# The key-selection mask of sparse decode attention: repeated over the heads by DMA and added on VectorE, where a matmul put it into PSUM

### What does this kernel compute?

```python
causal = jnp.arange(L, dtype=jnp.int32)[None, :] <= qpos[:, None]
score = jnp.where(causal[None], score, jnp.finfo(f32).min)
_, idx = lax.top_k(score, topk)                       # 256 keys for each token
...
k_sel, v_sel = gather_kv(idx)
...
logits = jnp.einsum('btkgd,btskd->btkgs', qg, k_sel.astype(f32)) * (HEAD_DIM ** -0.5)
logits = jnp.where(valid[:, :, None, None, :], logits, -jnp.inf)
prob = jax.nn.softmax(logits, axis=-1)
out = jnp.einsum('btkgs,btskd->btkgd', prob, v_sel.astype(f32))
```

### What does the change do?

The matmuls with `rep` go, and the constant with them. After the selection GpSimd writes `score` to a DRAM buffer, waits for it, and then a DMA for each piece reads its 8 rows 16 times into one of two SBUF buffers of 128x1088, one of them the place of `score` itself. VectorE adds the buffer to the logits in PSUM and leaves the sum in `prob` in SBUF; the maximum and the exponential read `prob`. TensorE may start the next piece's logits once the sum is there, and no longer waits for the exponential. In VectorE's order the scaling (`sa_p`) now follows the maximum (`sa_l`) at once. Several semaphores are merged to make room for new ones.

```diff
@@ vector_order @@
-        elif what in ("pa_t", "pa_v", "sa_l", "sa_p", "sa_v"):
+        elif what == "sa_l":
+            out += [(what, i), ("sa_p", i)] + held
+            held = []
+        elif what == "sa_p":
+            pass
+        elif what in ("pa_t", "pa_v", "sa_v"):
             out += [(what, i)] + held
             held = []
@@ buffers @@
+        mask_spill = nc.dram_tensor("mask_spill", [NS, KEYS], F32, kind="Internal").ap()
+        masks = [arena[:, k_at:k_at + KEYS], score]
@@ GpSimd @@
+            def mask(b):
+                if b >= 2:
+                    pool.wait_ge(sa_lg, b - 1)
+                src = mask_spill[TS * b:TS * (b + 1), :].rearrange("(o t) k -> o t k", o=1).broadcast_to((NH, TS, KEYS))
+                pool.dma_start(masks[b % 2], src).then_inc(mask_in[b % 2], 16)
+
+            pool.wait_ge(sbias_ready, 2)
+            pool.wait_ge(pa_lmm, 8)
+            pool.dma_start(mask_spill, score[0:NS, :]).then_inc(mask_out, 16)
+            pool.wait_ge(mask_out, 16)
+            mask(0)
+            mask(1)
             keys(1, 0)
             keys(1, 1)
             for b in range(1, NB):
                 if b < NB - 1:
                     keys(b + 1, 0)
+                    mask(b + 1)
                 values(b)
@@ TensorE, sa_l @@
-                    pe.wait_ge(sa_exp, b)
+                    pe.wait_ge(sa_lg, b)
                 for c in range(3):
                     w = 512 if c < 2 else NS
-                    mm(bank(5 + c, w), C("rep")[0:NS, P * b:P * (b + 1)], score[0:NS, 512 * c:512 * c + w],
-                       start=True, stop=False)
                     for j in range(2):
-                        last = mm(bank(5 + c, w), qz[:, j, b, :], KT[:, j, 512 * c:512 * c + w], start=False,
+                        last = mm(bank(5 + c, w), qz[:, j, b, :], KT[:, j, 512 * c:512 * c + w], start=(j == 0),
                                   stop=(j == 1))
@@ ScalarE, sa_l @@
                 act.wait_ge(sa_nb, b + 1)
-                if b:
-                    act.wait_ge(sa_pmm, b)
-                else:
-                    act.wait_ge(pa_tmm, 8)
-                logits = psum[:, 5:8, :].rearrange("p a b -> p (a b)")[:, 0:KEYS]
-                nc.scalar.activation(prob[:], logits, ACT.Exp, bias=small[:, 17:18], scale=QK_SCALE,
+                nc.scalar.activation(prob[:], prob[:], ACT.Exp, bias=small[:, 17:18], scale=QK_SCALE,
                                      accum_out=small[:, 18:19]).then_inc(sa_exp, 1)
@@ VectorE, sa_l @@
                 dve.wait_ge(sa_lmm, b + 1)
+                dve.wait_ge(mask_in[b % 2], 16 * (b // 2 + 1))
                 if b:
-                    dve.wait_ge(sa_exp, b)
+                    dve.wait_ge(sa_pmm, b)
+                else:
+                    dve.wait_ge(pa_tmm, 8)
                 logits = psum[:, 5:8, :].rearrange("p a b -> p (a b)")[:, 0:KEYS]
-                link(v.tensor_reduce(small[:, 16:17], logits, AX_X, ALU.max))
+                v.tensor_tensor(prob[:], logits, masks[b % 2], ALU.add).then_inc(sa_lg, 1)
+                dve.wait_ge(sa_lg, b + 1)
+                link(v.tensor_reduce(small[:, 16:17], prob[:], AX_X, ALU.max))
                 v.tensor_scalar(small[:, 17:18], small[:, 16:17], -QK_SCALE, None, ALU.mult).then_inc(sa_nb, 1)
```

More of the change, by code:

```diff
@@ L103, in constants @@
     nkb = np.where(nk > 0, 0.0, FMIN).astype(np.float32)
[L104 to L107, removed]
     iota = np.tile(np.arange(1, P + 1, dtype=np.float32), (P, 1))
@@ L112, in constants @@
              ("utri", utri), ("iota", iota), ("tri", tri), ("trib", trib), ("e8", e8), ("mpair", mpair.reshape(P, -1)),
-             ("nk", nk), ("nkb", nkb), ("rep", rep.reshape(P, -1)), ("row_of", row_of), ("row_in", row_in)]
+             ("nk", nk), ("nkb", nkb), ("row_of", row_of), ("row_in", row_in)]
     at, n = {}, 0
@@ L396, in build_program @@
         n_const = sum(w for _, w in const_at.values())
-        const = take(n_const)
+        const = take(n_const + 1024)
         def C(name):
@@ L428, in build_program @@
         qT = take(8 * T).rearrange("p (k t) -> p k t", k=8)
+        k_at = top[0]
         kT = take(2 * T).rearrange("p (k t) -> p k t", k=2)
@@ L530, in build_program @@
         states_out = sem("states_out")
-        pages_in, rows_ready = sem("pages_in"), sem("page_rows_ready")
+        rows_ready = sem("page_rows_ready")
         kx_in = [sem("index_keys_in_0"), sem("index_keys_in_1")]
         k_in = [sem("keys_in_0"), sem("keys_in_1")]
-        v_in, spill_out, spill_in, proj_in, outs_out = (sem(n) for n in (
-            "values_in", "spill_out", "spill_in", "proj_in", "outs_out"))
+        v_in, spill_out, loads_in, outs_out = (sem(n) for n in (
+            "values_in", "spill_out", "spills_and_proj_in", "outs_out"))
+        mask_out = sem("mask_out")
+        mask_in = [sem("mask_in_0"), sem("mask_in_1")]
         zeroed, pre_t, pre_cp, xt_mm, xt_cp, p_cp = (sem(n) for n in (
@@ L554, in build_program @@
             "pa_out"))
-        sa_tmm, sa_kcp, sa_lmm, sa_nb, sa_exp, sa_prob, sa_pmm, sa_pT, sa_vmm, sa_out = (sem(n) for n in (
-            "sa_keys_transposed", "sa_keys_copied", "sa_logits", "sa_max", "sa_exp", "sa_prob", "sa_transposed",
+        sa_tmm, sa_kcp, sa_lmm, sa_lg, sa_nb, sa_exp, sa_prob, sa_pmm, sa_pT, sa_vmm, sa_out = (sem(n) for n in (
+            "sa_keys_transposed", "sa_keys_copied", "sa_logits", "sa_masked", "sa_max", "sa_exp", "sa_prob", "sa_transposed",
             "sa_probT", "sa_pv", "sa_out"))
@@ L565, in build_program, with pass_sems @@
             "group_counted", "router_done"))
-        def pass_sems(w):
-            return {n: sem(f"{w}_{n}") for n in (
+        def pass_sems(w, *own):
+            return {n: sem(f"{w}_{n}") for n in own + (
                 "used", "select", "st_mm", "st_cp", "hg_mm", "hg_cp", "silu", "hid", "tr", "hT", "oa", "ob",
-                "sc_mm", "sc_add", "places", "gates", "split", "high", "hg_hi", "hT_hi")}
-        main, extra = pass_sems("main"), pass_sems("extra")
+                "sc_mm", "sc_add", "split", "high", "hg_hi", "hT_hi")}
+        main, extra = pass_sems("main"), pass_sems("extra", "places", "gates")
         ple_g, ple_sg, ple_y, ple_t, ple_o = (sem(n) for n in (
@@ L820, in second_pe @@
                 sum_sq(2, k)
-            pe.wait_ge(proj_in, 16)
+            pe.wait_ge(loads_in, 48)
             def back(j):
@@ L1305, in second_sp @@
                     sp.wait_ge(ss_mm, 3 * KD)
-                    sp.dma_start(proj, A["w_ple_proj"][0].rearrange("(k p) n -> p k n", p=P)).then_inc(proj_in, 16)
+                    sp.dma_start(proj, A["w_ple_proj"][0].rearrange("(k p) n -> p k n", p=P)).then_inc(loads_in, 16)
             for q in range(4):
@@ L1324, in _ @@
             sp.dma_start(pages[:], A["page_table"].rearrange("(o b) g -> o (b g)", o=1).broadcast_to((P, NB * NPG))
-                         ).then_inc(pages_in, 16)
+                         ).then_inc(vecs_in, 16)
             rows = [("ln1", V_LN1, 16), ("ln2", V_LN2, 16), ("ln3", V_LN3, 16), ("conv_b", V_CB, 8), ("b_a", V_BA, 8),
@@ L1362, in _ @@
                 weight(n)
-            sp.dma_start(const[:, head:], A["consts"][:, head:]).then_inc(consts_in, 16)
+            sp.dma_start(const[:, head:n_const], A["consts"][:, head:]).then_inc(consts_in, 16)
             sp.wait_ge(zeroed, 1)
@@ L1407, in _ @@
                     sp.wait_ge(sa_vmm, NB)
-                    sp.dma_start(back, branch_spill.rearrange("p (k t) -> p k t", k=KD + GSPILL)).then_inc(spill_in, 16)
-                    sp.dma_start(XT, x_spill.rearrange("p (k t) -> p k t", k=KD)).then_inc(spill_in, 16)
+                    sp.dma_start(back, branch_spill.rearrange("p (k t) -> p k t", k=KD + GSPILL)).then_inc(loads_in, 16)
+                    sp.dma_start(XT, x_spill.rearrange("p (k t) -> p k t", k=KD)).then_inc(loads_in, 16)
             sp.wait_ge(tail_cp, 2)
@@ L1516, in _ @@
                     sum_sq(0, k - 2)
-            pe.wait_ge(vecs_in, 16 * 14)
+            pe.wait_ge(vecs_in, 16 * 15)
             nc.tensor.transpose(bank(2)[:, 0:NV], vec_raw[0:NV, :], ident[0:NV, 0:NV]).then_inc(pre_t, 1)
@@ L2040, in page_row_numbers @@
             def page_row_numbers():
-                dve.wait_ge(pages_in, 16)
+                dve.wait_ge(vecs_in, 16 * 15)
                 dve.wait_ge(consts_in, 32)
@@ L2375, in evac @@
                     if i == 0:
-                        dve.wait_ge(spill_in, 32)
+                        dve.wait_ge(loads_in, 32)
                     gate = back[:, KD + i, :] if i < GSPILL else sgm[:, i % 4, :]
```

### What does the profiler show before the change?

How to read it: one execution, slowest core, us unless ns; L and a number is a source line. 1 busy time by engine, 2 the same in 40 slices (tenths; PEclk the granted TensorE clock), 3 DMA queues, 4 the chain that set the end, 5 groups by cost and what they waited for, 6 DMA issues and landing times.

```text
span 1955.0 us, 23219 instructions
## 1 busy us (share of the span) xinstructions
PE 1816.6 (93%) x9628; PEld 1526.7 (78%) x9628; DVE 1154.0 (59%) x1373; ACT 880.4 (45%) x982; POOL 118.4 (6%) x75
## 2 busy tenths in 40 slices
PE   5999889747999999999999899999999999996998
PEld 3899768746877778997897777887887788884898
DVE  4985547897862222323442536886886788885533
ACT  3333355344443435321223235775665666663322
POOL 0100004231320010000000000000000000000000
PEclk9999889878999999999999579999999999999999
DMA  7443433322454354473555237997998899995540
GB/s 221 130 130 99 124 86 89 84 86 65 122 173 140 135 175 147 123 276 120 169 151 169 70 119 241 362 367 257 341 341 290 293 335 342 350 320 148 148 114 27
DMA packets 385912, 365.51 MB, mean 187 GB/s; under 512 B 18388, under 2 KB 361476, under 8 KB 383688
## 3 DMA queue, kind: packets, MB, share of 16 engines
q1 hardware_dynamic: 381704, 345.07, 56.7%
q0 software_dynamic: 4096, 18.88, 2.7%
HBM read 353.19 MB, written 10.72 MB: 186 GB/s over the span
## 4 chain that ended last, share of the span: by engine, by line
PE 83%; DVE 11%; ACT 3%; issue 2%; DMA 1%; POOL 0%; DVEq 0%; SPq 0%; ACTq 0%
PE psum L1577 22%; PE psum L770 18%; PE psum L783 9%; PE psum L1564 7%; PE psum L844 6%; PE psum L732 4%; PE psum L1742 2%; PE psum L1505 2%; PE psum L753 2%; PE psum L1764 1%; PE psum L616 1%; PE psum L1739 1%; PE psum L837 1%; DVE weights_low L2095 1%; DVE arena L2239 1%
## 5 line engine op out<-in xcount | busy, mean ns | idle before, releaser
L1001 DVE TENSOR_TENSOR weights_low<-arena,weights_high 128x2048 fp32r<-128x2048 f32 x192 | 439.7, 2292 | 103.1 <-ACT weights_high L870 102.9
L1577 PE MATMUL psum<-input_high,weights_high 128*128 128x320 f32 x1264 | 406.7, 322 | 47.9 <-ACT arena L1886 25.5
L870 ACT ACTIVATE weights_high<-arena 128x2048 fp32r<-128x2048 f32 x192 | 367.6, 1915 | 108.1 <-PE psum L783 58.3
L1577 PE MATMUL psum<-input_low,weights_high 128*128 128x320 f32 x1264 | 396.1, 313 | 0.0
L1577 PE MATMUL psum<-input_high,weights_low 128*128 128x320 f32 x1264 | 395.7, 313 | 0.0
L1577 PEld LDWEIGHTS psum<-input_high,weights_high 128*128 128x128 f32 x1264 | 243.0, 192 | 65.2 <-ACT arena L1886 30.7
L1577 PEld LDWEIGHTS psum<-input_low,weights_high 128*128 128x128 f32 x1264 | 243.5, 193 | 1.1
L1577 PEld LDWEIGHTS psum<-input_high,weights_low 128*128 128x128 f32 x1264 | 242.6, 192 | 0.1
L2095 DVE TENSOR_TENSOR weights_low<-arena,weights_high 128x1024 fp32r<-128x1024 f32 x128 | 150.9, 1221 | 112.3 <-ACT weights_high L1823 112.3
L770 PE MATMUL psum<-weights_high,gathered_high 128*128 128x512 f32 x512 | 213.6, 417 | 0.0
L1823 ACT ACTIVATE weights_high<-arena 128x1024 fp32r<-128x1024 f32 x162 | 162.0, 1051 | 93.6 <-PE psum L1577 64.2
(11 more groups left out here) (312 smaller groups left out, 2385.1 us busy)
## 6 DMA issues: line engine op xcount, KB each, us to landing
arena<-in_w SPq DMA_DIRECT2D x384, 512.0 KB, 5.6
arena<-in_w_in SPq DMA_DIRECT2D x64, 1024.0 KB, 5.6
arena<-in_w_out SPq DMA_DIRECT2D x16, 1024.0 KB, 5.9
arena<-in_w_ple_gate SPq DMA_DIRECT2D x16, 1024.0 KB, 6.2
arena<-in_w_br_rnn SPq DMA_DIRECT2D x8, 1024.0 KB, 5.3
arena<-in_w_br_attn SPq DMA_DIRECT2D x8, 1024.0 KB, 5.2
branch_spill<-arena SPq DMA_DIRECT2D x14, 320.0 KB, 6.6
arena<-branch_spill SPq DMA_DIRECT2D x1, 4480.0 KB, 16.7
```

The lines of the kernel that those rows point to most:

```text
L870: nc.scalar.activation(stage[m % STG][0][:], mslots[m % MRING], ACT.Identity).then_inc(s["high"], 1)
L1001: v.tensor_tensor(lo[:], mslots[m % MRING], hi[:].bitcast(F32), ALU.subtract).then_inc(s["split"], 1)
L1577: last = mm(acc[0:m, 0:T], x[:, P * k:P * k + m], y[:], start=(k == 0 and n == 0), stop=(k == KD - 1 and n == 2))
```

### How long did it take before?

| what | value |
|---|---|
| time, median of 3 runs | 1957.49 us (1956.63 to 1961.32) |
| the profiled execution: its time, its span | 1956.76 us, 1955.0 us |
| busy over the span: TensorE, VectorE, ScalarE, GpSimd | 93%, 59%, 45%, 6% |
| the eight pieces of the sample's attention | about 564 to 800 us |
| VectorE's maximum over 128x1088 of PSUM (L2284), x8 | 1292 ns each |
| ScalarE's exponential of 128x1088 (L1989), x8 | 1171 ns each |
| VectorE's scaling of 128x1088 (L2290), x8 | 786 ns each |
| TensorE without work ahead of the transposes of the probabilities (L1754), 560 to 810 us | 3.4 us in 3 waits |

### Faster or slower?

Change in run time: -1.3%.

The kernel after took 1933.45 us (median of 4 runs, 1932.11 to 1933.95), the kernel before 1959.4 us in the same comparison (4 runs, 1956.63 to 1963.3). The ratio is 0.9865, with a 95% interval from 0.9845 to 0.9885, so about 26 us less. The profiled executions, with spans of 1955.0 us before and 1931.8 us after (1956.76 and 1933.95 us as executions), differ by less, 23.2 us: that execution of before was one of its quicker ones (a later median of 25 runs was 1958.35 us), and that of after the slowest of its four.

What follows compares the result with a forecast made beforehand. The prediction took TensorE to bound the kernel where the change acts. 1957.5 - 19.7 us, with shorter waits set against later splitting and held evictions at zero, gave 1937.8 us, stated as 1938.0, range 1931.0 to 1947.0.

Steps and rivals of the forecast that it cites:

- TensorE sets the pace there: In the 30 us from 610 us TensorE is busy for all 30.00 us, so what leaves its queue leaves the time.
- The forecast's first term: Three mask matmuls leave TensorE's queue in each piece: 2.46 us a piece, 19.7 us over eight.
- The longer softmax chain: Chain to the probabilities grows by VectorE's 1.29 us add, to about 5.3 us; TensorE has 9 us of work and wait ahead.
- the new order of VectorE: Scaling no longer behind weight splitting: about 1 to 2 us of 3.4 us waits go, set against later splitting and evictions.
- The held evictions: A held eviction may make TensorE wait some tenths of a us in a piece; netted to zero with the shorter waits.
- The mask is asked for a piece ahead, so it is hidden: Each piece's mask load, 0.56 MB, takes 2.7 us at 203 GB/s and adds no time.

### Why the forecast held, and what in it missed

**The main cause.** The change takes the matmuls that repeated the mask out of TensorE's queue, in a stretch where TensorE hardly rests: the logits of a piece fell from 6.79 to 3.82 us, 2.97 us, eight times, 23.8 us. With the mask matmuls alone left out of the kernel before, and nothing in their place, the stretch from the first piece's logits to the last piece's value matmuls shrank by 24.4 us. With the whole change it shrank by 26.15 us (from 227.11 to 200.96), and the median of all executions by 26 us.

**The reading that TensorE sets the pace there** was right. From 560 to 800 us TensorE was busy for 28.12 to 30.00 us of every 30 us in the kernel before, at a granted clock of 1.00, and what was taken off its queue came off the stretch: 23.8 us of logits gone and 24.4 us of the stretch.

**The forecast's first term was too small.** It took the cost of the mask matmuls from their own starts, twice 1.05 us and 0.36 us, 2.46 us a piece and 19.7 us in all. Their removal measured 2.97 us. Those matmuls read 64 partitions, their neighbours 128, and TensorE pays about 0.19 us whenever the count changes, on the way in as well as out. The starts of a mask matmul hold 0.19 us of its two changes (1.05 us, and 0.86 us where nothing changes); the other 0.19 us are hidden in its neighbours, where the two matmuls of queries and keys over 512 keys took 1.91 us and not 1.72 us. Two kernels show it. With the mask matmul widened to 128 partitions a piece's logits took 5.76 us, and the stretch was 8.8 us shorter, although twice as many rows were read. With the same matmuls grouped, two changes in place of six, the logits took 6.01 us. Hence of the 23.8 us some 8 us were the price of the changes, and about 15.5 us the columns themselves.

**The longer softmax chain and the new order of VectorE, in which the scaling follows the maximum at once, were set against each other at zero.** The chain was sized rightly: the added pass took 1.29 us, and the probabilities were ready 2.6 us ahead of TensorE. But the new order was worth more than the 1 to 2 us it was given. Alone in the kernel before it shortened the stretch by 4.6 us (all 5.1 us of idle weight loads ahead of the probabilities' transposes went). And it was what took the added pass out of these waits: with the whole change but the old order, the weight loads there were idle for 13.2 us, each of the six waits 1.35 us longer than before the change (8.1 us in all, and a lower clock behind one of them cost 1.6 us more), the stretch took 214.05 us in place of 200.96, and the kernel 1944.54 us. Half of the gain in the stretch would have been lost with the old order.

**The held evictions** were expected to stop TensorE for some tenths of a microsecond in each piece. They did so twice in eight pieces, 0.71 us each time by the starts of the matmuls (0.96 us of idle weight loads), only in the two pieces where short units of 16 matmul instructions stood on both sides of the logits. In the kernel before with the new order alone they never did. So what was set at zero came to 1.8 us less: 4.6 us of waits gone, 1.4 us of evictions and 1.4 us of late keys (next paragraph) added. That it came so near zero was partly luck, as the waits were put too low and the late keys were not thought of.

**"The mask is asked for a piece ahead, so it is hidden"** held for the loads of the mask, although they took a median of 5.9 us to land and not the estimated 2.7 us. It missed what stood behind it: the second piece's keys were gathered after GpSimd had waited for the mask and for its write to DRAM (2.69 us), 6.66 us later than in the kernel before, and took 9.5 us to land in place of 4.4 us. TensorE waited 1.4 us for them. With that gather moved ahead of the wait for the write the first piece's logits, with the wait behind them, went from 5.22 to 3.82 us.

By the starts of TensorE's matmuls the account closes within the stretch: -23.8 (logits) - 0.6 (changes ahead of them) - 4.6 (waits for probabilities) + 1.4 (keys) + 1.4 (evictions) = -26.2 us, against 26.15 us measured. The forecast of 19.7 us less was 6 us short, 4.7 us of it by the changes of partition count (24.4 us in place of 19.7). The measured 1933.45 us still lie in the range of 1931 to 1947 us.

### What carries over to other kernels?

- Price an instruction on TensorE by taking the whole group of its neighbours with and without it: a matmul that reads another number of partitions also slows the ones around it. If such a matmul has to stay, pad it with zeros to the neighbours' count, or put all of its kind side by side: here the first gave 8.8 us and the second 6.3 us of the stretch, where leaving the matmuls out gave 24.4 us.
- Before an engine with free time is given a pass, look at what stands behind that pass in its queue and in the next engine's. Here 1.29 us of VectorE in a chain with no slack cost 1.35 us per wait, six times, under one order, and under another no wait of this kind, with two of 0.71 us for evictions in its place.
- A wait put into a queue that issues DMA delays all that is issued behind it, also what has nothing to do with it. Here it was a gather of keys, 6.66 us later than before.
- Look for the same cost elsewhere. The kernel after still has matmuls over 64 partitions (the values of the 64 new tokens), twice in each piece (L1785):

```profile
650.27 0.43 PE L1785 MATMUL psum<-arena 64*128 64x64 f32 x2
650.63 2.00 PE L1782 MATMUL psum<-arena 128*128 128x64 f32 x16
```

  By the starts such a matmul (x2) takes 0.36 us, where the mask matmul of 64 columns, widened to 128 partitions, took 0.17 us. From that difference alone, padding them would give 2 x 0.19 us a piece, 3 us in all; this is an estimate that no run here tests.

### What did the hardware show that was not expected?

- A change between 64x128 and 128x128 fp32 matmuls cost 0.19 us each way at the full clock, and the weight load then began with its matmul and not under the matmul before it (0.11 us ahead where key transposes follow the logits). A 64-row matmul of 512 columns (1.05 us) was dearer than one of 128 rows (0.86 us) among 128-row neighbours. The Trainium skill, in "TensorE: Matmul & The Clock Gate", LDWEIGHTS (loading the stationary operand), says that the time of a weight load goes by its columns and not its rows. The trace agrees: 0.18 us on average for 64x128 and 0.19 us for 128x128 in the logits of the kernel before.
- With the whole change but VectorE's old order, one wait of 2.49 us on TensorE was followed by a granted clock of 0.50 (1.2 GHz) within about a microsecond, for some 3 us, which cost 1.6 us on top of the wait. This happened at one of that kernel's six waits, while two others were as long; the waits of 1.1 us in the kernel before were followed by no fall within the pieces.
